# A first projection in eight full banks: dots a tile ahead, the norm's row applied at the end, the shift's row as one product

### What does this kernel compute?

```python
mod = (c @ w_mod + b_mod)[:, None, :]
sh1, sc1, g1, sh2, sc2, g2 = jnp.split(mod, 6, axis=-1)
h = rms_norm(x, norm_mix) * (1.0 + sc1) + sh1
u = h @ w_in
u_conv, u_q, u_kv, u_gate, u_lx, u_lg = jnp.split(u, IN_SPLITS, axis=-1)
y_lru = rglru_block(u_lx, u_lg, ...)
```

### What was edited?

- The loads are reordered: each weight unit comes with the k-tiles that need it, and units 1 and 2 are cut the other way (unit lx1 now holds blocks 2 and 3 of k-tiles 0 to 3).
- The dot product of k-tile k + 1 is done ahead of the low half of k-tile k. All low halves of the weights are made by VectorE; GpSimd makes none.
- The projection fills eight banks of 512 columns: blocks 0, 1 and 2 in the loop over k-tiles (block 2 by a table), block 3 behind it, its first bank around the sums of squares and the spread of the factors, which goes through one bank in two halves.
- RSB is put on each block in one operation of 1024 columns.
- The shift's product takes HH's last 128 columns as the weights and 256 columns of w as the moving operand; its last two rows are turned by products with IDENT's last two columns, and added on VectorE for all four blocks at once.
- The attention masks, the chain for softplus(lam) and the low half of vc change their place on VectorE.
- The final norm uses the semaphores of the earlier one.

```diff
             for k in range(KT):
                 load_mod0(k)
+                if k == 0:
+                    load_unit("lx0")
                 load_x(k)
-                if k in (0, 3):
-                    load_unit(f"lx{k // 3}")
-            load_unit("lx2")
-            load_unit("lx3")
+                if k in (2, 4, 5):
+                    load_unit(f"lx{k - 1 if k == 2 else k - 2}")
...
                                channel_multiplier=-1).then_inc(s["table_made"], 1)
-            make_low(pool, "lx2")
-            make_low(pool, "lx3")
...
+            hi("lx0")
             h_high(0)
-            hi("lx0")
             square(0)
             h_high(1)
             square(1)
             h_high(2)
+            hi("lx1")
             square(2)
             h_high(3)
-            hi("lx1")
             h_high(4)
             square(3)
+            hi("lx2")
             h_high(5)
             square(4)
+            hi("lx3")
             h_high(6)
+            square(5)
             h_high(7)
-            hi("lx2")
-            hi("lx3")
-            square(5)
             square(6)
             square(7)
             act.wait_ge(s["x_recip"], 1)
             act.activation(RSTD, RTMP, ACT.Sqrt).then_inc(s["x_rstd"], 1)
-            act.wait_ge(s["rs_mm"], 1)
-            act.activation(RSB[:, 6 * P:S], PS[:, 7, 0:2 * P], ACT.Copy).then_inc(s["rs_out"], 1)
-            act.wait_ge(s["rs_mm"], 2)
-            act.activation(RSB[:, 0:6 * P].rearrange("p (b t) -> p b t", t=P), PS[:, 0:6, HW - P:HW], ACT.Copy).then_inc(s["rs_out"], 1)
+            for h in range(2):
+                act.wait_ge(s["rs_mm"], h + 1)
+                act.activation(RSB[:, h * HW:(h + 1) * HW], PS[:, 6, :], ACT.Copy).then_inc(s["rs_out"], 1)
+            act.wait_ge(s["lam_abs"], 1)
+            act.activation(SPT[2], SPT[1], ACT.Exp, scale=-1.0).then_inc(s["lam_exp"], 1)
             hi("kc")
             act.wait_ge(s["wm_used"], 2 * KT)
             act.activation(HH[:, :, S], GSH0, ACT.Copy).then_inc(s["sh_hi"], 1)
             hi("vc")
-            act.wait_ge(s["lam_abs"], 1)
-            act.activation(SPT[2], SPT[1], ACT.Exp, scale=-1.0).then_inc(s["lam_exp"], 1)
-
-
+
+
+            act.wait_ge(*unit_used("lx3"))
+            act.activation(BT[:].rearrange("p (a b) -> p a b", a=2), PS[:, 0:2, 0:2 * P], ACT.Copy).then_inc(s["beta_in"], 1)
+            act.wait_ge(s["lx_beta"], 1)
             for c in range(CC):
-                act.wait_ge(s["lx_beta"], 1 + c // 2)
+                act.wait_ge(s["lx_ev"], c + 1)
                 act.activation(LXT[:, c, 0:S], LXT[:, c, 0:S], ACT.Identity, bias=BETA[:, c:c + 1]).then_inc(s["lx_out"], 1)
...
-            def lx_products(bank, c, k, span):
-
-                a, n = span
-                wh, wl = halves(f"lx{2 * (c // 2) + k // 4}", 4)
+            def lx_products(c, b, k):
+
+                wh, wl = halves(f"lx{2 * (k // 4) + c // 2}", 4)
                 cs = slice(c % 2 * P, (c % 2 + 1) * P)
                 for i, (w, h) in enumerate(((wh, HH), (wl, HH), (wh, HL))):
-                    ins = pe.matmul(PS[:, bank, 0:n], w[:, k % 4, cs], h[:, k, a:a + n],
+                    ins = pe.matmul(PS[:, 2 * c + b, :], w[:, k % 4, cs], h[:, k, b * HW:(b + 1) * HW],
                                     start=(k == 0 and i == 0), stop=(k == KT - 1 and i == 2))
                 return ins
 
-            SPANS = [(0, PW), (PW, PW), (2 * PW, PW)]
-
+            THIRD_AT = [(), (), (0, 1, 2), (3,), (), (4, 5), (6,), (7,)]
             for k in range(KT):
                 if k % 4 == 0:
-                    wait_unit(pe, f"lx{k // 4}")
+                    wait_unit(pe, f"lx{2 * (k // 4)}")
                 pe.wait_ge(s["h_lo"], k + 1)
                 for c in range(2):
-                    for b in range(3):
-                        ins = lx_products(3 * c + b, c, k, SPANS[b] if b < 2 else (2 * PW, PW - 2))
+                    for b in range(2):
+                        lx_products(c, b, k)
+                for k2 in THIRD_AT[k]:
+                    if k2 % 4 == 0:
+                        wait_unit(pe, f"lx{2 * (k2 // 4) + 1}")
+                    for b in range(2):
+                        ins = lx_products(2, b, k2)
             ins.then_inc(s["lx_mm"], 1)
 
-            def lx_bank(bank, c, b):
-
-                for k in range(KT):
-                    if k % 4 == 0:
-                        wait_unit(pe, f"lx{2 + k // 4}")
-                    ins = lx_products(bank, c, k, SPANS[b])
-                    if (c, b) == (3, 2) and k % 4 == 3:
-                        ins.then_inc(s["w_mm"], 1)
-                return ins
-
-            lx_bank(6, 2, 0)
+            def spread_rs(h):
+
+                for j in range(4 * h, 4 * h + 4):
+                    last = pe.matmul(PS[:, 6, (j % 4) * P:(j % 4 + 1) * P], RSTD[:, j:j + 1].to_broadcast([P, P]), IDENT[:], start=True, stop=True)
+                last.then_inc(s["rs_mm"], 1)
 
             pe.wait_ge(s["const_set"], 1)
             pe.wait_ge(s["sq_added"], KT - 1)
             for j in range(NB):
-                last = pe.matmul(PS[:, 7, j:j + 1], SQA[:, j * P:(j + 1) * P], ONES[:, 0:1], start=True, stop=True)
+                last = pe.matmul(PS[:, 6, j:j + 1], SQA[:, j * P:(j + 1) * P], ONES[:, 0:1], start=True, stop=True)
             last.then_inc(s["ss_mm"], 1)
-            pe.wait_ge(s["ident_made"], 1)
-            pe.wait_ge(s["x_rstd"], 1)
-            for j in (6, 7, 0, 1, 2, 3, 4, 5):
-                out = PS[:, 7, (j - 6) * P:(j - 5) * P] if j >= 6 else PS[:, j, HW - P:HW]
-                last = pe.matmul(out, RSTD[:, j:j + 1].to_broadcast([P, P]), IDENT[:], start=True, stop=True)
-                if j in (7, 5):
-                    last.then_inc(s["rs_mm"], 1)
-            pe.wait_ge(s["rs_out"], 1)
-            lx_bank(7, 2, 1).then_inc(s["lx_mm"], 1)
+            for k in range(KT):
+                lx_products(3, 1, k)
+                if k == 3:
+                    pe.wait_ge(s["ident_made"], 1)
+                    pe.wait_ge(s["x_rstd"], 1)
+                    spread_rs(0)
+                if k == 5:
+                    pe.wait_ge(s["rs_out"], 1)
+                    spread_rs(1)
+            pe.wait_ge(s["rs_out"], 2)
+            for k in range(KT):
+                ins = lx_products(3, 0, k)
+            ins.then_inc(s["lx_mm"], 1)
+
+            pe.wait_ge(s["sh_lo"], 1)
             pe.wait_ge(s["lx_ev"], 1)
-            lx_bank(0, 3, 0)
-            lx_bank(1, 3, 1).then_inc(s["lx_mm"], 1)
-
-            pe.wait_ge(s["sh_lo"], 1)
-            pe.wait_ge(s["lx_ev"], 5)
-            for c in range(2):
-                for k in range(KT):
-                    for i, w in enumerate(halves(f"lx{k // 4}", 4)):
-                        ins = pe.matmul(PS[:, 7, 2 * c:2 * c + 2], w[:, k % 4, c * P:(c + 1) * P], HH[:, k, S:NW],
+            for k in range(KT):
+                for n in range(2):
+                    for i, w in enumerate(halves(f"lx{2 * (k // 4) + n}", 4)):
+                        ins = pe.matmul(PS[:, n, 0:2 * P], HH[:, k, NW - P:NW], w[:, k % 4, :],
                                         start=(k == 0 and i == 0), stop=(k == KT - 1 and i == 1))
-                    if c and k % 4 == 3:
+                    if k % 4 == 3:
                         ins.then_inc(s["w_mm"], 1)
-            pe.wait_ge(s["hl_pad"], 1)
-            lx_bank(2, 2, 2).then_inc(s["lx_mm"], 1)
-            lx_bank(6, 3, 2)
+
+            def turn_beta():
+
+                pe.wait_ge(s["beta_in"], 1)
+                for c in range(CC):
+                    last = pe.matmul(PS[:, 1, 2 * c:2 * c + 2], BT[:, c * P:(c + 1) * P], IDENT[:, P - 2:P], start=True, stop=True)
+                last.then_inc(s["beta_mm"], 1)
...
+            pe.wait_ge(s["lx_ev"], 3)
+            pe.wait_ge(s["hl_pad"], 1)
+            turn_beta()
             chan("kc", full(3))
             lru_gate(0, 0)
-            pe.wait_ge(s["lx_ev"], 7)
+            pe.wait_ge(s["lx_beta"], 1)
             chan("vc", full(0))
...
+            def lx_out_scaled(c):
+
+                scaled(LXT[:, c, :], PS[:, 2 * c:2 * c + 2, :], 0, S, "lx_ev", 2)
+
+            mod0_row(0)
+            scale_col(0)
+            low("lx0")
+            h_low(0)
+            mod0_row(1)
+            scale_col(1)
+            for k in range(1, KT):
+                if k + 1 < KT:
+                    mod0_row(k + 1)
+                    scale_col(k + 1)
                 h_low(k)
-                if k in (2, 4, 6):
-                    add_squares(k // 2)
+                if k in (3, 5, 6):
+                    add_squares(k - 2 if k == 3 else k - 3)
+                if k in (2, 4, 5):
+                    low(f"lx{k - 1 if k == 2 else k - 2}")
             for k in range(4, KT):
                 add_squares(k)
+            lam = col("lam", 0, CC)
+            link(dve.tensor_scalar(SPT[0], lam, -1.0, None, ALU.mult))
```

(78 more changed lines are left out.)

### What did one profiled run look like?

One profiled execution on the slowest core, in us unless ns is written; L12 is line 12 of the kernel. 1 busy time (PEld: TensorE's weight loads), 2 busy tenths in 40 slices (PEclk: granted clock), 3 DMA queues, 4 the chain that ended last, 5 costly groups with the idle time before them and its releaser, 6 DMA issues.

```text
span 485.5 us, 5817 instructions; the slowest of 8 cores (469.5 to 485.5 us)
## 1 busy us (share of the span) xinstructions
PE 433.7 (89%) x2123; PEld 341.3 (70%) x2123; DVE 350.1 (72%) x622; ACT 228.3 (47%) x322; POOL 12.6 (3%) x28
## 2 busy tenths in 40 slices
PE   0666789999999999999999999999995999999964
PEld 0666788999999788557666665766443788887743
DVE  3676877765897955999987748654435789887864
ACT  2533322143517796533234242243135796866761
POOL 5000400000000000000000000000000000000000
PEclk9989977799999999999999998879998899999997
DMA  7995068420544607999689898837599799999951
GB/s 226 334 335 172 26 172 250 133 74 24 137 129 135 164 31 188 302 329 329 172 273 311 229 309 268 267 122 250 157 289 334 209 320 335 337 303 326 333 192 44
DMA packets 30413, 107.65 MB, mean 222 GB/s; under 512 B 3376, under 2 KB 4272, under 8 KB 30384
## 3 DMA queue, kind: packets, MB, share of 16 engines
q1 hardware_dynamic: 30384, 107.28, 71.2%
HBM read 106.74 MB, written 0.52 MB: 221 GB/s over the span
## 4 chain that ended last, share of the span: by engine, by line
PE 73%; DVE 13%; DMA 6%; issue 3%; ACT 3%; SPq 0%; DVEq 0%; ACTq 0%
PE PS L1065 19%; PE PS L931 12%; PE PS L1048 11%; PE PS L1281 5%; DMA RAWU<-units 5%; PE PS L1127 5%; PE PS L989 4%; PE PS L1106 3%; PE PS L954 3%; DVE WM L1316 3%; DVE SQA L1335 3%; PE PS L1115 2%; PE PS L865 2%; ACT HH L570 2%; PE PS L966 1%
## 5 line engine op out<-in xcount | busy, mean ns | idle before, releaser
L1065 PE MATMUL PS<-RAWU,OWNH 128*128 128x512 f32 x128 | 61.3, 611 | 0.5 <-DVE GM L1674 0.5
L865 PE MATMUL PS<-HH,HIU 128*128 128x342 f32 (+1 forms) x96 | 34.4, 358 | 25.2 <-DVE HL L1353 24.6
L758 ACT ACTIVATE PT<-PS 128x512 f32<-128x512 f32 (+1 forms) x32 | 16.6, 543 | 72.1 <-PE PS L1115 72.1
L362 DVE TENSOR_TENSOR LOU<-RAWU,HIU 128x1024 fp32r<-128x1024 f32 x35 | 41.8, 1221 | 9.3 <-ACT HIU L356 9.0
L356 ACT ACTIVATE HIU<-RAWU 128x1024 fp32r<-128x1024 f32 x37 | 38.1, 1054 | 9.6 <-DMA RAWU<-units 9.4
L1316 DVE CUSTOM_DVE_ANT_0 MP<-MP,CROW,COLS 128x1024 f32<-128x1024 f32 x24 | 30.2, 1281 | 12.5 <-DMA MP<-mod_rest 12.3
L865 PEld LDWEIGHTS PS<-HH,HIU 128*128 128x128 f32 x96 | 20.5, 214 | 26.5 <-issue 16.0
L1065 PEld LDWEIGHTS PS<-RAWU,OWNH 128*128 128x128 f32 x128 | 22.9, 194 | 20.2 <-issue 19.2
L1127 PEld LDWEIGHTS PS<-V,PT 128*128 128x128 f32 x208 | 28.2, 202 | 8.5 <-issue 7.7
L865 PE MATMUL PS<-HH,LOU 128*128 128x342 f32 (+1 forms) x96 | 33.5, 349 | 0.0
L865 PE MATMUL PS<-HL,HIU 128*128 128x342 f32 (+1 forms) x96 | 33.2, 346 | 0.0
(11 more groups left out here) (285 smaller groups left out, 976.3 us busy)
## 6 DMA issues: line engine op xcount, KB each, us to landing
RAWU<-units SPq DMA_DIRECT2D x119, 512.0 KB, 9.1
MP<-mod_rest SPq DMA_DIRECT2D x24, 512.0 KB, 8.1
RAWX<-units SPq DMA_DIRECT2D x21, 512.0 KB, 9.2
WM<-mod SPq DMA_DIRECT2D x16, 512.0 KB, 8.4
XT<-x_turned SPq DMA_DIRECT2D x8, 512.0 KB, 12.6
RAWU<-mod_rest SPq DMA_DIRECT2D x8, 512.0 KB, 6.2
BM<-b_merge SPq DMA_DIRECT2D x3, 512.0 KB, 7.8
CROW<-c_row SPq DMA_DIRECT2D x1, 512.0 KB, 7.0
```

The source lines that it names most:

```text
L362: dve.tensor_tensor(low_half(name), raw(name), high_half(name).bitcast(F32), ALU.subtract).then_inc(s["lx_lo" if u not in LOWS else "w_lo" ...
L865: ins = pe.matmul(PS[:, bank, 0:n], w[:, k % 4, cs], h[:, k, a:a + n], start=(k == 0 and i == 0), stop=(k == KT - 1 and i == 2))
L1065: last = pe.matmul(out, h[:, k, :], w[:, i, :], start=(k == 0), stop=(k == nk - 1))
```

### How long did it take before?

| | before |
|---|---|
| time, median of 3 | 488.02 us |
| profiled execution, its own time | 487.22 us |
| span of its slowest core (core 5) | 485.5 us |
| TensorE busy in the span | 433.7 us (89%) |
| VectorE busy | 350.1 us (72%) |
| ScalarE busy | 228.3 us (47%) |
| GpSimd busy | 12.6 us (3%) |
| mean granted clock of TensorE, core 5 | 0.951 |
| busy from 10 to 60 us: TensorE / VectorE | 33.3 / 36.0 us |
| granted clock 60 to 70, 70 to 80, 80 to 90, 90 to 100 us | 0.69, 0.99, 0.50, 1.00 |
| TensorE busy, 95 to 170 us | 75.0 of 75 us |
| VectorE busy, 95 to 110 and 110 to 125 us | 10.6 and 8.3 of 15 us each |

### Did it help?

Faster: a run takes 3.6% less time than it did.

The changed kernel takes 468.42 and 472.01 us, against 487.69 us (median of four runs, 485.97 to 489.67) for the kernel before: ratio 0.964, 95% interval 0.955 to 0.973. The forecast of 470 us (464 to 477) holds. In some executions the cores of one die run several per cent longer at a lower clock; their times are left out, and of such a profile only cores are read whose clock was not lowered up to the point in question.

A forecast was written before the change was run, and what follows sets the result against it. TensorE was to bound once VectorE's loop ended: 52 + 3.1 + 3.2 + 11 + 1 + 3.9 + 2 = 76 us to the later projection, 19 less than 95.0; with 1 us of loss allowed, 470 us, 464 to 477 in 8 of 10 cases.

The forecast's parts named there:

- VectorE's last low half: First loop: VectorE's last low half was put at 44 us instead of 49.4, after which TensorE bounds.
- 7.7 us of waits for ScalarE's high halves: First loop: low halves wait 7.7 us in all for ScalarE's high halves; a dot product one tile ahead removes this.
- 52: First loop: with the third channel block filling its gaps, the end was put near 52 us.
- the clock: Behind the shift: 48 products cost 9.96 us instead of 7.6 at granted clock 0.50; 256 columns avoid that fall.
- the sums: Norm, behind the first loop: the sums were put at 3.1 us.
- the spread's products: Norm, behind the sums: the spread was put at 3.2 us.
- The shift with its copy and turn: Ahead of the later projection: 32 products of 256 columns 3.9 us; copy, turn and their round trip about 2 us.
- 24.6 us of idle time: First projection, until 95.0 us: TensorE was said to idle 24.6 us for the low halves of h.
- what is won there is not lost behind it: TensorE is saturated behind the first projection, so the gain reaches the end nearly whole; 1 us of loss allowed.
- 9 us of VectorE's work: VectorE carries some 9 us more work into the later projection's stretch, with 11 us free from 95 to 125 us.
- The rival: Behind the first projection: carried work makes VectorE late at every eviction, TensorE waits, 491 us; slower given 0.03.
- the width as such: First projection: 192 products of 512 columns take about 44 us, 288 of 342 columns 45.4.

### Why was the prediction right?

The time was right, and so was the larger part of the reasoning: idle time of TensorE and its low clock in the first projection were the gain. One step missed, by 3.1 us, and a term that was sized too small gave back 2.2. That the two times, 468.42 and 472.01 us, lie on both sides of the 470 us is therefore in part luck.

**Main cause of the outcome.** The kernel became 3.6% faster because TensorE, which bounds it, is kept at work in the first projection: later work is placed in the gaps, and with the gaps most of the falls of its clock go. From its first product to the later projection it idled 13.0 us before and 5.2 us after on the slowest core; and its time at the half clock level (1.2 GHz) fell from 20.6 to 3.4 us in the median of the cores, which is worth at most half of the difference, 8.6 us. Undoing the placement in the changed kernel shows it: with the third channel block's products put behind the loop over the k-tiles, and nothing else, the start of the convolution's input projection, which follows the later projections, came 6.9 us later; with the norm's spread waited for alone 2.6 us; with the dots behind the low halves 3.4 us; with 2 moving columns in the shift's products 1.8 us; with all four, 15.9 us (median of the six cores that show only the two clock levels up to there), which is all that the change had gained there.

**Wrong: VectorE's last low half at 44 us instead of 49.4.** It ended at 50.6 us, later than before. The forecast took the 7.7 us of waits for ScalarE's high halves off VectorE's path. They fell only to 2.7, and other waits took their place: those for the rows of w_mod rose from 5.0 to 9.6 us, since the loads (290 to 339 GB/s from 10 to 40 us, 305 to 351 before) had become what the early loop waits for; and ScalarE, working in order behind a square that waited for VectorE, gave the fourth weight unit and the last high half 2.2 and 2.3 us late. With the dots put back behind the low halves the later projection started 3.4 us later, so the look-ahead is worth that, while the forecast had the last low half 5 us earlier. The loop therefore ended at 55.1 us, not 52.

**Too small: the clock.** The forecast took back 2.4 us of products and some of the shift's 6.15 us, for the fall from 80 to 90 us alone. Two more falls went with the gaps on core 5: behind the loop's 3.85 us gap, and around the norm. (The one around the norm stays on five of the eight cores, 3.4 us long, and costs them about 1.6 us.) At full clock the sums took 1.93 us instead of the 3.1 of the forecast, and the spread's products 2.1 instead of 3.2. The shift with its copy and turn came to 5.9 us, as forecast (3.9 + 2). So the later projection started at 77.1 us where 76 was forecast, 3.1 us lost in the loop and 2.2 won back behind it.

**Misread: 24.6 us of idle time.** The forecast opens with 24.6 us in which TensorE idles for the low halves. 16.0 of them were ahead of the first product, where little changed (15.3 after; in the medians of the cores 16.25 and 15.45). The sum did not use the number, but as a measure of what there was to win it was three times too large.

**Right: what is won there is not lost behind it.** From the first product of the later projection to that of the convolution's input it takes 82.2 us before and 82.3 after (medians of the cores), and the 15.9 us gained by then are found again in the time, which fell by 17.5 us. The forecast had 9 us of VectorE's work carried into that stretch (scaling, masks, the low half for v) and allowed 1 us for it; VectorE was busy 18.7 of the 20 us from 80 to 100 us, and TensorE never waited for it there. The rival, that VectorE would be late at every eviction (491 us), shows in no row.

**Right: the width as such is worth little.** The forecast had 44 us for the wide products and 45.4 for the narrower ones. 288 products of 342 columns at 0.157 us are 45.2 us, 192 of 512 at 0.232 are 44.5.

**What stays open.** From the start of the convolution's input projection to the end the cores took 297 to 308 us, in the median 305.5 in the kernel before, 303.0 in the changed one and 300.0 to 303.9 with one step undone. Whether the change gains something there too is not shown, nor what makes the difference; it is this scatter of the slowest core that makes the ratios of single steps (0.975, 0.976, 0.988 of the kernel before) coarser than that start. GpSimd's part and the order of the loads were not run by themselves: only the traces show that four square additions took 9.28 us beside GpSimd's subtractions and 5.00 without, and that the first product comes 0.8 us earlier. Around the norm, one-column sums and short waits stand close together, and no run separates them.

### What carries over to other kernels?

When the engine that bounds a kernel waits in a loop for one that feeds it, first look whether later work with operands already at hand can be issued into the gaps; here that was worth twice as much as speeding up the feeding engine, whose wait only moved to the next resource. Count the time that TensorE spends at its lower clock as a cost of the gaps and of very narrow products, and read it behind them as well: making 32 products narrow cost nothing where they stood and 1.8 us in what followed. Before idle time is called winnable, take out the wait for the first input.

### What did the runs show of the hardware?

- 32 matmuls of 2 columns, one every 0.11 us without a gap, were followed by a fall of the clock on all eight cores: on three of them in their midst (the distance of two starts goes to 0.21 us), on one with the last, on four in the 0.8 us wait behind them. With 256 columns at the same place, and the same wait behind, the clock fell on none. The Trainium skill, "Perfetto Trace Analysis", section "Matmul Optimizations", asks for matmuls back to back in batches, as the engine scales its power with its use; by that rule alone the narrow products would have kept the clock, and here they did not.
- When the norm's spread was waited for alone, with waits of no more than 0.8 us each between the one-column sums and the spread's products, the clock fell there on all eight cores. With other products in these waits it still fell on five of eight, behind a wait of 0.5 us and the one-column sums; where 11 us of products came ahead of the sums without a gap or a wait, it fell on none.
- A fall of 3.4 us cost about 1.6 us: cores with it took 22.0 to 22.1 us from the sums of squares to the later projection, and 20.3 to 20.5 us without it and without a wait for the shift's last dot.
- The first products run at the half level though the granted clock is shown as 1.00: 342 columns every 0.285 us until 21.5 us before, 512 columns every 0.43 us until 18.4 us after, and 0.157 and 0.23 us from there on (core 5). The Trainium skill, "TensorE: Matmul & The Clock Gate", section "What you observe", tells of such a slow start of sustained work, and the timelines agree.
